# Prompt attention and paged sample attention of a hybrid decoder step as one phase

## The edit

`fox_prompt` and `sample_attn` are replaced by `attention`, which runs after `past_gates_and_sample_retention`. Each step takes one head of the prompt, the values of batch t and the keys of batch t + 1. The events of the two sides are merged when the program is built, by estimated TensorE times, into one list that all engines follow; between two uses of the page bank ("s_turn", "s_flip") at least 0.85 of estimated time of prompt work is placed while there is any. To fit eight PSUM banks and the on-chip memory, the looks have one bank (two before), the scores two (four), key page transposes and the probabilities' transposes share one (four, and one), the key ring holds two groups of four pages (four before), the value ring one chunk (two before); a head's natural queries and keys have one buffer (two), and so has its output.

```diff
+def attention(nc, io):
+        def merge(fox, samp):
+            out, since = [], 9.0
+            whole = sum(e[0] for e in fox) * 0.97, max(sum(e[0] for e in samp), 1e-6)
+            done, at = [0.0, 0.0], [0, 0]
+            while at[0] < len(fox) or at[1] < len(samp):
+                pick = 1 if at[0] == len(fox) or (at[1] < len(samp) and done[1] / whole[1] <= done[0] / whole[0]) else 0
+                if pick == 1 and at[0] < len(fox) and samp[at[1]][1] in ("s_turn", "s_flip") and since < SPACE:
+                    pick = 0
+                ...
+        SPACE = 0.85
+        opening = merge(fox_opening(), samp_events(True, False))
+        events = [merge(fox_events(last), samp_events(not last, True)) for last in (False, True)]
...
-        nat = ph.sb("qk_natural", [P, 2, 2, PT, HD])
+        nat = ph.sb("fox_natural", [P, 2, PT, HD])
-        k_ring = ph.sb("k_ring", [P, RING, KG, W])
+        k_ring = ph.sb("samp_k_ring", [P, 2, KG, W])
-        v_ring = ph.sb("v_ring", [P, 2, KG, 2, W])
+        v_ring = ph.sb("samp_v_ring", [P, KG, 2, W])
-        ps_n = ph.ps("ps_n", [P, 2, G])
-        ps_k = ph.ps("ps_k", [P, 4, G])
+        ps_n = ph.ps("fox_ps_n", [P, G])
+        ps_k = ph.ps("fox_ps_k", [P, 2, G])
-        ps_t = ph.ps("ps_t", [P, KG, G])
-        ps_p = ph.ps("ps_p", [P, KG, P])
+        ps_t = ph.ps("samp_ps_t", [P, G])
...
             def look(t, i, par, dt, g, b, c, n):
-                pe.wait_ge(*(maxed.at(t, n - 2) if n >= 2 else maxed.at(t - 1, n - 2 + steps)))
+                pe.wait_ge(*(maxed.at(t, n - 1) if n else maxed.at(t - 1)))
             def score(t, i, par, g, s, kt):
-                pe.wait_ge(*(exped.at(t, s - 4) if s >= 4 else exped.at(t - 1, s - 4 + steps)))
+                pe.wait_ge(*(exped.at(t, s - 2) if s >= 2 else exped.at(t - 1, s - 2 + steps)))
+            def s_turn(t, i, par, n, p):
+                b = t + 1
+                pe.wait_ge(kp_in[n % 2][p], 16 * (b * (NKG // 2) + n // 2 + 1))
+                free = page_bank_read(t, "s_turn", (n, p))    # the copy of the bank's use before
+                if free:
+                    pe.wait_ge(*free)
+                for a in range(PAIRS):
+                    last = pe.transpose(ps_t[:, a * PAGE:(a + 1) * PAGE], k_ring[:, n % 2, p, a * P:(a + 1) * P], ident[:, :])
+                last.then_inc(s_turned.sem, 1)
...
         forget_gates(nc, io)
-        fox_prompt(nc, io)
         past_gates_and_sample_retention(nc, io)
-        sample_attn(nc, io)
+        attention(nc, io)
```

More of the change, by code:

```diff
@@ L1083, in _ @@
                                          op1=ALU.add).then_inc(added, 1)
-def sample_attn(nc, io):
+def attention(nc, io):
     with ExitStack() as ctx:
-        ph = Phase(nc, ctx, "samp")
+        ph = Phase(nc, ctx, "att")
+        GQ = SEQ // G
+        B4 = G // P
+        steps = sum(B4 * (g + 1) for g in range(GQ))
+        MROW = 96
         NP = io["n_pages"]
-        HT = H * NS
         PAIRS = H // 2
@@ new lines, in cut_width, with fox_opening, samp_events @@
+        def cut_width(over):
+            return 1.0 - 0.25 * max(over, 0)
+        def fox_opening():
+            out = [(0.45, "turn", 1, j, OPEN + j) for j in range(2 * GQ)]
+            out += [(0.46, "look", 1, 0, b, 0, b) for b in range(B4)]
+            return out + [(0.45, "top", 1, 0, XU - 2)]
+        def samp_events(k, v):
+            out = []
+            if k:
+                out.append((0.0, "s_place"))
+            if v:
+                out.append((0.0, "s_exp_new"))
+            for n in range(NKG):
+                c, y = n // 2, n % 2
+                if v and y == 0 and c + 1 < NVC:
+                    out.append((0.0, "s_exp", 0, c + 1))
+                if k:
+                    out.append((0.45, "s_turn", n, 0))
+                if v and n == 0:
+                    out.append((0.45, "s_flip", 0))
+                if k:
+                    out.append((0.45, "s_turn", n, 1))
+                    if n:
+                        out.append((1.0, "s_score", n - 1))
+                if v:
+                    out.append((1.0, "s_weigh", c, y))
+                if k and n == 0:
+                    out.append((0.3, "s_score_new"))
+                if k and n and n % 2 == 0:
+                    out.append((0.0, "s_keep", c - 1))
+                if k and n == 0:
+                    out.append((0.0, "s_bias_new"))
+                if k:
+                    out.append((0.45, "s_turn", n, 2))
+                if k and n and n % 2 == 0:
+                    out.append((0.0, "s_top", c - 1))
+                if v and n == 1:
+                    out.append((0.2, "s_flip_new"))
+                if k:
+                    out.append((0.45, "s_turn", n, 3))
+                if v and y == 1 and c + 1 < NVC:
+                    out.append((0.45, "s_flip", c + 1))
+                if v and n == NKG - 2:
+                    out.append((0.0, "s_total"))
+            if v:
+                out += [(0.2, "s_weigh_new"), (0.1, "s_move")]
+            if k:
+                out += [(1.0, "s_score", NKG - 1), (0.3, "s_keep", NVC - 1)]
+            if v:
+                out += [(0.3, "s_moved"), (0.6, "s_pick")]
+            if k:
+                out += [(0.6, "s_top", NVC - 1), (0.4, "s_negate")]
+            if v:
+                out += [(0.4, "s_share"), (0.6, "s_rows")]
+            if k:
+                out.append((0.3, "s_exp", 1, 0))
+            return out
@@ new lines, in attention @@
+        share = ph.sb("samp_share", [P, 2])
+        parts = ph.sb("samp_parts", [P, 2])
+        whole = ph.sb("samp_whole", [P, 2])
+        factor = ph.sb("samp_factor", [P, 2])
+        masked = ph.sb("samp_masked", [P, 2, 2, HD])
+        picked = ph.sb("samp_picked", [P, 2, HD])
+        scaled = ph.sb("samp_scaled", [P, HD])
+        out_s = ph.sb("samp_out", [P, NB, HD])
+        nat_s = prob_s[0:ROWS]
+        ps_n = ph.ps("fox_ps_n", [P, G])
+        ps_k = ph.ps("fox_ps_k", [P, 2, G])
@@ new lines, in attention @@
+        ps_o = ph.ps("fox_ps_o", [P, G])
+        ps_x = ph.ps("fox_ps_x", [P, G])
+        ps_t = ph.ps("samp_ps_t", [P, G])
+        ps_s = ph.ps("samp_ps_s", [P, G])
+        ps_v = ph.ps("samp_ps_v", [P, 4, P])
+        new_at, flip_at, stat_at = ps_v[:, 2, 0:NS], ps_v[0:NS, 3, :], ps_v[:, 2, 2 * NS:2 * NS + 2]
+        consts_in = ph.sem("consts_in")
+        head_in = ph.sem("head_in")
+        v_in = [ph.sem(f"v_in{c}") for c in range(2)]
+        cum_in = [ph.sem(f"cum_in{c}") for c in range(2)]
@@ new lines, in attention @@
+        pool_set = ph.sem("pool_rows_set")
+        pool_passed = ph.sem("pool_passed")
+        pe_passed = ph.sem("pe_passed")
+        s_consts_in = ph.sem("s_consts_in")
+        sel_cut = ph.sem("s_sel_cut")
+        qk_kept = ph.sem("s_qk_kept")
+        bd_zeroed = ph.sem("s_bd_zeroed")
+        setup = ph.sem("s_setup")
+        set_pe = ph.sem("s_setup_pe")
+        kp_in = [[ph.sem(f"s_k_in{x}_{p}") for p in range(KG)] for x in range(2)]
+        rel_in = [ph.sem(f"s_rel_in{x}") for x in range(2)]
@@ L1169, in sample_attn @@
+        vp_in = [ph.sem(f"s_v_in{y}") for y in range(2)]
+        v_new_in = [ph.sem(f"s_v_new_in{x}") for x in range(2)]
+        s_stored = ph.sem("s_stored")
+        placed = ph.count("s_placed")
+        s_turned = ph.count("s_turned", NP, 2 * KG)
+        k_even = ph.count("s_k_even", NP // 2, KG)
+        k_odd = ph.count("s_k_odd", NP // 2, KG)
+        s_scored = ph.count("s_scored", NKG, 4)
         s_kept = ph.count("s_kept", NVC)
         s_maxed = ph.count("s_maxed", NVC)
-        new_scored = ph.count("new_scored")
@@ L1202, in batches @@
-        def batches(eng, work):
-            work((0, 0, 0), None)
-            work((1, 0, 1), (0, 0, 0))
-            with eng.Fori(0, NB // 2 - 2) as i:
-                work((2 * i + 2, i + 1, 0), (2 * i + 1, i, 1))
-                work((2 * i + 3, i + 1, 1), (2 * i + 2, i + 1, 0))
-            work((NB - 2, NB // 2 - 1, 0), (NB - 3, NB // 2 - 2, 1))
-            work((NB - 1, NB // 2 - 1, 1), (NB - 2, NB // 2 - 1, 0))
-            work(None, (NB - 1, NB // 2 - 1, 1))
-        def opening(t):
-            return isinstance(t, int) and t == 0
@@ new lines, in run, with one, step, ahead @@
+        def run(handlers):
+            def one(t, i, par, listed):
+                for kind, *rest in listed:
+                    if kind in handlers:
+                        handlers[kind](t, i, par, *rest)
+            def step(t, i, par):
+                one(t, i, par, events[static(t, H - 2)])
+            return one, step
+        def ahead(t, i, par, dt):
+            return (t + 1, i + par, 1 - par) if dt else (t, i, par)
+        def set_rows(eng, par, done):
+            eng.memset(k_b[HD:P, par, :].bitcast(F32), 0.0)
+            eng.memset(q_b[HD:P, par, :].bitcast(F32), 0.0).then_inc(done, 1)
+            eng.wait_ge(done, 1)
+            eng.memset(k_b[MROW:MROW + 2, par, :].bitcast(F32), 1.0)
```

(172 more changed lines are left out.)

966 lines of the change are left out of this document (355 added, 611 removed).

## The computation

```python
def fox_prompt(q, k, v, logf):          # 2048 x 2048, causal, per head
    s = einsum('bqhd,bkhd->bhqk', qi, k) * scale
    s = s + ci[..., None] - cum_t[:, :, None, :]
    s = where(qpos >= kpos, s, NEG_INF)
    return einsum('bhqk,bkhd->bqhd', softmax(s), v)

def fox_sample(q, k, v, logf, k_past, v_past, logf_past):   # k_past = pool[page_table]
    s_past = einsum('bqhd,bkhd->bhqk', q, k_past) * scale + cn[..., None] + rel
    s_new = einsum('bqhd,bkhd->bhqk', q, k) * scale + cn[..., None] - cn   # causal
    p = softmax(concatenate([s_past, s_new]))
    return p[..., :P] @ v_past + p[..., P:] @ v
```

## Baseline

| what | value |
|---|---|
| median of three runs | 4241.34 us |
| profiled execution, own time | 4238.19 us |
| its span | 4236.6 us |
| TensorE busy | 3589.8 us (85%) |
| VectorE busy | 1704.0 us (40%) |
| ScalarE busy | 1395.3 us (33%) |
| GpSimd busy | 372.3 us (9%) |
| mean granted TensorE clock | 0.921 |

### One profiled run, no edit

One profiled execution on the slowest core, in us unless ns is written; L12 is line 12 of the kernel. 1 busy time (PEld: TensorE's weight loads), 2 busy tenths in 40 slices (PEclk: granted clock), 3 DMA queues, 4 the chain that ended last, 5 costly groups with the idle time before them and its releaser, 6 DMA issues. The chain is left out here.

```text
span 4236.6 us, 65891 instructions
## 1 busy us (share of the span) xinstructions
PE 3589.8 (85%) x21028; PEld 2665.7 (63%) x21028; DVE 1704.0 (40%) x3182; ACT 1395.3 (33%) x2381; POOL 372.3 (9%) x630
## 2 busy tenths in 40 slices
PE   6999799969999957887888477599996968959998
PEld 5888688745555534555555355488874746748887
DVE  3222311154545533333333167533334655653333
ACT  3111200023343312332333045433335655642222
POOL 0000000010000001333333311000000000000000
PEclk9999899979999968999999588699997989979999
DMA  5333522212112058999999645533324334242221
GB/s 146 114 112 134 154 98 100 79 34 41 20 20 40 6 112 252 369 361 350 357 370 373 195 161 196 179 124 124 124 103 154 124 94 143 80 154 84 85 87 68
DMA packets 376243, 627.39 MB, mean 148 GB/s; under 512 B 125225, under 2 KB 175186, under 8 KB 376019
## 3 DMA queue, kind: packets, MB, share of 16 engines
q1 hardware_dynamic: 334242, 488.40, 34.8%
q0 software_dynamic: 41792, 136.48, 9.2%
HBM read 489.52 MB, written 135.22 MB: 147 GB/s over the span
## 5 line engine op out<-in xcount | busy, mean ns | idle before, releaser
L1524 PE MATMUL samp_ps_t<-samp_ident,samp_k_ring 128*128 128x128 f32 x2048 | 306.2, 290 | 119.6 <-DMA samp_k_ring<-cache_k 112.2
L123 PE MATMUL in_ps_z<-in_w_hi,in_u_hi 128*128 128x512 f32 x952 | 374.4, 393 | 38.1 <-DVE in_w_lo L156 38.1
L1524 PEld LDWEIGHTS samp_ps_t<-samp_ident,samp_k_ring 128*128 128x128 f32 x2048 | 230.3, 146 | 270.2 <-issue 132.9
L124 PE MATMUL in_ps_z<-in_w_lo,in_u_hi 128*128 128x512 f32 x952 | 373.4, 392 | 0.0
L125 PE MATMUL in_ps_z<-in_w_hi,in_u_lo 128*128 128x512 f32 x952 | 373.1, 392 | 0.0
L1285 POOL DMA_DIRECT2D samp_v_ring<-cache_v x512 | 275.7, 539 | 533.8 <-issue 531.7
L1393 DVE COPY samp_kt<-samp_ps_t 128x512 f32<-128x512 f32 x256 | 175.2, 689 | 319.5 <-PE samp_ps_t L1524 317.9
L841 PE MATMUL fox_ps_o<-fox_prob,fox_v_one 128*65 128x512 f32 (+3 forms) x640 | 279.1, 533 | 0.0
L710 ACT ACTIVATE fox_prob<-fox_ps_k 128x512 f32<-128x512 f32 (+1 forms) x320 | 170.5, 533 | 258.9 <-DVE fox_ps_k L762 146.1
L1318 ACT COPY samp_kt<-samp_ps_t 128x512 f32<-128x512 f32 x256 | 146.8, 585 | 290.7 <-PE samp_ps_t L1524 290.1
L123 PEld LDWEIGHTS in_ps_z<-in_w_hi,in_u_hi 128*128 128x128 f32 x952 | 180.7, 190 | 77.1 <-issue 28.7
(11 more groups left out here) (365 smaller groups left out, 6774.4 us busy)
## 6 DMA issues: line engine op xcount, KB each, us to landing
samp_k_ring<-cache_k SPq DMA_DIRECT2D x512, 256.0 KB, 6.1
samp_v_ring<-cache_v POOLq DMA_DIRECT2D x512, 256.0 KB, 5.3
tail_a_hi<-a_hi SPq DMA_DIRECT2D x34, 512.0 KB, 5.8
tail_a_lo<-a_lo SPq DMA_DIRECT2D x34, 512.0 KB, 6.0
in_w_stage<-w_in_even SPq DMA_DIRECT2D x64, 256.0 KB, 6.5
lru_u_hi<-u_hi SPq DMA_DIRECT2D x8, 2048.0 KB, 8.0
lru_u_lo<-u_lo SPq DMA_DIRECT2D x8, 2048.0 KB, 13.6
in_x<-x SPq DMA_DIRECT2D x17, 512.0 KB, 3.8
```

The costliest lines, as they stand in the source:

```text
L123: pe.matmul(out, act_hi, w_hi, start=start, stop=False)
L124: pe.matmul(out, act_hi, w_lo, start=False, stop=False)
L1524: last = pe.transpose(ps_t[:, p, a * PAGE:(a + 1) * PAGE], k_ring[:, r, p, a * P:(a + 1) * P], ident[:, :])
```

## Timing with the edit

The kernel needs nearly the same time, 0.37% less.

The merged kernel takes 4224.07 us (median of 11 runs, 4218.11 to 4239.08) against 4242.05 us before in the same comparison (11 runs, 4236.5 to 4247.22). The ratio is 0.9963, 95% interval 0.9953 to 0.9973: 18 us less, where 117 us less were forecast (4125 us). The time lies just outside the range of 4030 to 4220 us.

The account below looks back on a forecast made before the run. TensorE's work plus its stalls was taken to bound the merged phase: 1225 + 45 + 15 + 90 = 1375 us against 1480, 105 us less, and perhaps 10 us more from overlap, so 4125 us, range 4030 to 4220 us.

Parts of the forecast that it names:

- What bounded it: Prompt attention bound by TensorE, DMA share 0.14; paged sample attention by key and value transfers, share 0.97; merged, DMA stops binding.
- the 220 forecast: Transfer rate over the merged phase: 340 GB/s over 785 us becomes 194 over 1375, plus 26.
- The two phases before: Prompt attention and paged sample attention with its tail, unmerged: about 650 + 830 = 1480 us.
- The work term: TensorE's busy time in the merged phase: 588.5 of prompt attention plus 636.4 of sample attention, 1225 us.
- the 10 us forecast from overlapping with neighbours: Transposes that stood alone would partly overlap with neighbouring work once merged, worth perhaps 10 us more.
- Start and opening: Merged phase: 15 us for the start, about 45 us idle while first-batch keys have only head 0's opening as filler.
- The stall term: Merged phase: waits at the single look and page-transpose banks, 320 looks and 576 turns at 0.1 us each, 90 us.
- The route to the other side: Every page turn and look waits in full for its copy or reduction, 0.35 us each, 310 us, about 4320 us; slower: 0.10.

## Review

### Why the prediction had the direction right and the size wrong

**Main cause.** Merging did take away the waits for transfers, and a new wait gave nearly all of it back. TensorE was idle 243 us of the two phases before and 238 us of the merged one. Its waits for key and value pages fell from 144 to 10 us; its waits before looks at the scores grew by 103 us (13.5 to 116.8), before the maxima by 18 us, and for page copies by 35 us, nearly all of these at the start of the phase. The merged kernel has one PSUM bank for the looks, and its list of events sends up to four looks after one score, with little or nothing between them; each of them waits until VectorE has read the last. With the same work, the same banks and only the looks spread over the list (and the transposition of the maxima one score later), the kernel took 4129.5 us, 95 us less than merged, and the look waits in the steady part, after the opening, were 26 us instead of 115.

**What bounded it: right.** The prediction had prompt attention bound by TensorE and sample attention by its transfers, and said that transfers would cease to bind. DMA share was 0.95 over sample attention and is 0.65 over the merged phase, and of the waits for the key ring (107.6 us in the rows it used) one of 9.1 us is left, for the first page. The transfers moved at 199 GB/s over the phase, near the 220 forecast.

**The two phases before: small miss.** They were put at 1480 us and took 1489.

**The work term: right in sum, in part by luck.** 1225 us was forecast as the sum of the busy times; the merged phase shows 1232 us. But the whole of both phases before, with their starts and the tail, was busy 1246 us, and 29 us of the 1232 belong to an opening at a low clock: that much busy time went when the opening had a second page bank. Whether transposes gained the 10 us forecast from overlapping with neighbours is not shown; no run separates it.

**Start and opening: right as idle time.** 15 us for the start and 45 us for the opening, in which the first batch's keys have little prompt work between them, were forecast, both estimates for which no row was given; the trace shows 19 and 48 us idle (155 - 107). But taking idle time alone misses its price: with a second page bank in the opening, where 33 us of page waits stood, the kernel took 4173.0 us, 51 us less. Of these 22 are idle time and 29 busy time, as the granted clock rose from about 0.6 to 1.00 in the middle of the opening.

**The stall term: this is the step that failed.** The prediction priced 320 looks and 576 page turns alike, at an estimated 0.1 us each, 90 us in all. After the opening the idle time was 167 us: 115 us at the looks (0.36 us each over 320), 30 us before the maxima, which the sum did not hold, under 5 us at the page turns, and the rest in small items. So 90 us was 77 us too few, which is most of the 95 us by which the phase (1470 us) was longer than the forecast's sum (1375 us). An average over all uses of a bank was the wrong form. What counts is how many uses stand close behind the last one, and that can be read from the list of events in the change: by its own estimated times 16 of a head's 40 looks follow another with less than 0.9 us between, and the trace has 15 waits a head. For the page bank the same change has a rule that keeps uses 0.85 apart; with that rule off the kernel took 4363.0 us, with 135 us of waits for page copies. The prediction charged the page turns in spite of this rule, and gave the looks, which have no such rule, no more.

**The route to the other side: real, not taken.** It was that each of 896 uses waits 0.35 us, 310 us in all, giving 4320 us; by the prediction's own terms (1225 + 45 + 15 + 310 = 1595 us against 1480) it is about 4356 us. With the page rule off the kernel came to 4363 us, but that the sizes meet is luck: the waits for page copies, looks and maxima after the opening were 191 us there, and 65 us of the loss was busy time.

**What a look wait consists of.** Cutting the reduction from up to 512 to 128 columns (the rest of the columns left out of the maximum) gave 4176.9 us and left 77 of 115 us of look waits. The reduction of 0.29 us that remains is, by estimate, some 31 us of these 77, so about 69 of the 115 us were the reduction itself. The rest, not split further by any run, has the mask in it and other work ahead in VectorE's queue: in one case of 2.17 us it was the split of the next head's queries, a reduction of sample scores and a page copy.

**Is it the bank or the merging?** The kernel before, with one look bank instead of two and nothing merged, took 4473 us, 230 us more (one run). So the bank alone costs TensorE at least as much without the merging: 144 us of look waits, against 117 in the merged phase, where sample work stands between some of the looks, and on top 99 us of longer busy time at a lower clock. With the looks spread and two banks in the opening the merged kernel took 4075.6 us, ratio 0.9607 (0.9591 to 0.9623): what merging was worth with most of its two new waits gone. The spread order was not tried on the unmerged kernel; with two look banks that one has 13.5 us of look waits and 14.2 us before the maxima to lose. Nor was a second look bank tried in the merged kernel.

### What to carry to other kernels

When two phases with different bounds are merged, the saved buffers are paid for in waits between engines: for every bank that loses its double, list the places where two uses follow each other with less between them than the reader needs (here waits of 0.8 us were the most common, for a reduction of 0.69 us, and one with other work ahead in the queue was 2.17 us), and price those, not the average use. An order fixed when the program is built should keep such uses apart by a rule for each single bank, not for one of them. And count a run of short waits by more than their sum where the granted clock falls under it.

### What the runs showed of the hardware

Short waits, one behind the other, can hold the granted clock low as long idle times do. In the merged kernel's opening no wait for a page copy is longer than 0.9 us, and the granted clock stood at 0.59 to 0.63 from 980 to 1100 us, between the two levels of 1.2 and 2.4 GHz and nearer to the lower: from 980 to 1010 us most groups of four page transposes took 1.08 to 1.12 us, and a few took 0.63 us. With the second bank and the same matmuls the clock was 1.00 from 980 to 1020 us, and the opening's 450 matmuls were busy 78 us instead of 107. Such waits do not lower it at once: with the page rule off, waits of 0.8 to 0.9 us stood in the opening from 957 us on, with one of 2.0 us, and the granted clock was 0.98 from 960 to 980 us, then 0.85, 0.75 and 0.65 in stretches of 20 us, and 0.60 from 1040 to 1060 us. In the kernel before with one look bank it was 0.85 over prompt attention instead of 0.94, and busy time was 99 us longer; how much of that is the clock no run separates. The Trainium skill, in "TensorE: Matmul & The Clock Gate", section "A second HAM failure mode: psum-queue depth-cycling", tells of a bf16 kernel in which brief idle moments between groups of matmuls that cycle through PSUM banks keep switching the clock between its two levels. The merged kernel's opening agrees, with groups of transposes at both levels and the mean of 0.59 to 0.63. In the steady part of the merged kernel, with 167 us idle in 1283 us, the clock stayed at 0.98; what sets the two cases apart is not shown.

TensorE's busy time is no fixed quantity. The same 10083 matmuls of the merged phase were busy 1194 us with the looks apart and two banks in the opening, 1224 us with the looks apart alone, 1232 us in the merged kernel and 1297 us without the page rule, at mean clocks of 0.96, 0.93, 0.93 and 0.95; so the last is not the work of a lower clock. The Trainium skill, in "Trainium Kernel Development and Optimization", section "Performance Expectations", warns that matmul busy time is a poor measure of the distance to the limit, as matmuls are pipelined. The trace agrees that it is no fixed measure of the work, and a forecast from summed busy times carries that much doubt.
